# Local attention of a hybrid encoder with both key heads in one unit

## The edit

Branch B's two key heads of one block of queries are handled together, so that layer and block give one unit instead of two. The scores of a unit fill two whole banks of 512 columns, the row statistics have eight columns, and the sinks are laid out in another order, by four small loads in place of two. A unit turns into two banks and fills one bank of values. The slots of all stages are renumbered: the first unit starts a slot later and the index scores of the second block (matmuls and their drain) a slot sooner. In VectorE's steps, the softmax now stands ahead of branch D's low part. The diff, cut:

```diff
-ATTN = [("B", 0, 0), ("B", 0, 1), ("B", 1, 0), ("B", 1, 1), ("C", 0, 0), ("C", 0, 1)]
+ATTN = [("B", 0), ("B", 1), ("C", 0), ("C", 1)]
 def turned_blocks(i):
-    return 1 if ATTN[i][0] == "B" else ATTN[i][2] + 1
+    return 2 if ATTN[i][0] == "B" else ATTN[i][1] + 1
...
-PE_AT = {"latT": 5, "TI": 5, "kv": 7, "wT": 9, "TK": 8, "idx0": 10, "TQ": 11, "idx1": 14, "TC": 15, "TJ": 16,
+PE_AT = {"latT": 5, "TI": 5, "kv": 7, "wT": 9, "TK": 8, "idx0": 10, "TQ": 11, "idx1": 13, "TC": 16, "TJ": 17,
          "spatial": 12, "mixed": 12, "yaT": 13, "ydT": 14}
-S_AT = [13, 15, 17, 19, 23, 25]
-T_AT = [15, 17, 19, 21, 25, 27]
-Y_AT = [17, 19, 21, 23, 26, 28]
+S_AT = [14, 18, 23, 25]
+T_AT = [16, 20, 25, 27]
+Y_AT = [18, 23, 26, 28]
 INDEXED_AT = (12, 15)
...
-             (("yaT",), 3), (("S", 0, 0), 0), (("S", 0, 1), 1), (("idx", 1, 0), 0), (("idx", 1, 1), 1),
-             (("ydT", 0), 2), (("ydT", 1), 3), (("TC",), 3)]
+             (("yaT",), 3), (("idx", 1, 0), 0), (("idx", 1, 1), 1), (("S", 0, 0), 0), (("S", 0, 1), 1),
+             (("ydT", 0), 2), (("ydT", 1), 3), (("TC",), 0)]
...
-N_PARAMS = 15
+N_PARAMS = 17
...
-                    *((sinks[HD * a:HD * a + HD], b_sinks[l].rearrange("(k a o) -> a k o", k=2, a=2)[a].partition_broadcast(HD))
-                      for a in range(2)),
+                    *((sinks[HD * a:HD * a + HD, o],
+                       b_sinks[l].rearrange("(k a o) -> a o k", k=2, a=2)[a, o].partition_broadcast(HD))
+                      for a in range(2) for o in range(2)),
...
-                        for cc in range(2):
-                            h, n = 2 * odd + cc, chunk_keys(tb, cc)
-                            e = nc.scalar.activation(probs[:, h, 0:n], mix[:, bank, cc * P:cc * P + n], ACT.Exp,
+                        for part in range(4):
+                            h, n = 4 * odd + part, chunk_keys(tb, part % 2)
+                            e = nc.scalar.activation(weights_b[:, h, 0:n], mix[:, bank, part * P:part * P + n], ACT.Exp,
                                                      scale=SCALE, bias=row[:, 1, h:h + 1], accum_out=row[:, 4, h:h + 1])
...
-                    s_in = mix[:, first:first + 2, 0:2 * P].rearrange("p o (c k) -> p o c k", c=2)
+                    s_in = mix[:, first:first + 2, :].rearrange("p o (x k) -> p (o x) k", k=P)
...
+                elif tb == 0:
+                    parts = [(weights_b[:, cc::2, 0:chunk_keys(tb, cc)], factor[:, cc::2]) for cc in range(2)]
                 else:
-                    n = 2 * CHUNK if m == "B" else keys(tb)
-                    parts = [(probs[:, :, 0:n], row[:, 6, :])]
+                    parts = [(weights_b, factor)]
...
                     if s == INDEXED_AT[tb]:
                         index_scores(l, tb)
+                for i in range(len(ATTN)):
+                    if s == T_AT[i] - 1:
+                        softmax_out(l, i)
+                for i in range(len(ATTN)):
+                    if s == S_AT[i]:
+                        softmax_in(l, i)
                 if s == PE_AT["ydT"]:
                     dve.wait_ge(*y_hi.nth(l, 2))
...
-                for i, (m, kv, tb) in enumerate(ATTN):
-                    if s == T_AT[i] - 1:
-                        softmax_out(l, i)
-                for i in range(len(ATTN)):
-                    if s == S_AT[i]:
-                        softmax_in(l, i)
                 if s == PE_AT["yaT"]:
...
                             for h in range(4):
-                                n = chunk_keys(tb, h % 2) if m == "B" else P
-                                ins = nc.tensor.transpose(mix[0:n, bank, h * P:(h + 1) * P],
-                                                          probs[:, h, k * P:k * P + n], ident[:])
+                                if m == "B":
+                                    n = chunk_keys(tb, h % 2)
+                                    src = weights_b[:, 4 * (h // 2) + 2 * k + h % 2, 0:n]
+                                else:
+                                    n, src = P, probs[:, h, k * P:(k + 1) * P]
+                                ins = nc.tensor.transpose(mix[0:n, bank, h * P:(h + 1) * P], src, ident[:])
```

More of the change, by code:

```diff
@@ L154, in mixer_uses @@
              (("TQ", 0), 2), (("TQ", 1), 3), (("spatial",), 1), (("mixed",), 2),
-             (("yaT",), 3), (("S", 0, 0), 0), (("S", 0, 1), 1), (("idx", 1, 0), 0), (("idx", 1, 1), 1),
-             (("ydT", 0), 2), (("ydT", 1), 3), (("TC",), 3)]
-    for i, (m, _, tb) in enumerate(ATTN):
+             (("yaT",), 3), (("idx", 1, 0), 0), (("idx", 1, 1), 1), (("S", 0, 0), 0), (("S", 0, 1), 1),
+             (("ydT", 0), 2), (("ydT", 1), 3), (("TC",), 0)]
+    for i, (m, tb) in enumerate(ATTN):
         if i + 1 < len(ATTN):
@@ L204 @@
            22: (1, 5, 7), 23: (1, 7, 8)}
-DVE_STEPS = 132
+DVE_STEPS = 122
 class Signal:
@@ L260, in trunk_kernel @@
         top8 = sb("top8", [P, 8])
-        row = sb("row", [P, 8, 4])
+        row = sb("row", [P, 8, 8])
         za = probs_t[:].rearrange("p t h q -> p t (h q)")
@@ L462, in chunked_queries @@
             return qk_t[:, 3 + 2 * kv:5 + 2 * kv, :].rearrange("p a t -> p (a t)")
+        weights_b = probs[:].rearrange("p h (a k) -> p (h a) k", a=2)
         def chunk_keys(tb, cc):
@@ L837, in exps @@
             def exps(l, i):
-                _, _, tb = ATTN[i]
+                _, tb = ATTN[i]
                 act.wait_ge(*row_max.nth(l, i + 1))
@@ L856, in exps, with y_high @@
                 e.then_inc(exp_ready.sem, 1)
-            def y_high(l, dst, scale, *use, n=None):
+            def y_high(l, dst, scale, *use, k=2, n=N):
                 act.wait_ge(*mix_is_full(l, *use))
-                src = mix[:, mix_bank(*use), :] if n is None else mix[:, mix_bank(*use), 0:n]
-                return nc.scalar.activation(dst, src.rearrange("p (k t) -> p k t", k=2), ACT.Copy, scale=scale)
+                src = mix[:, mix_bank(*use), 0:n]
+                return nc.scalar.activation(dst, src.rearrange("p (k t) -> p k t", k=k), ACT.Copy, scale=scale)
             def steps(l, s):
@@ L936, in steps @@
                     if s == Y_AT[i]:
-                        if i == 4:
+                        if i == 2:
                             act.wait_ge(*main_is_full(l, "out", "A", 1, 1))
-                        hi, k0 = Y[m][0], 2 * kv if m == "B" else 0
-                        y_high(l, hi[:, k0:k0 + 2, tok(tb)], 1.0, "Y", i, n=2 * P).then_inc(y_hi.sem, 1)
+                        k = 4 if m == "B" else 2
+                        y_high(l, Y[m][0][:, 0:k, tok(tb)], 1.0, "Y", i, k=k, n=k * P).then_inc(y_hi.sem, 1)
                 if s == WO:
@@ L1192, in softmax_in @@
             def softmax_in(l, i):
-                m, kv, tb = ATTN[i]
+                m, tb = ATTN[i]
+                heads = 8 if m == "B" else 4
                 for odd in range(2):
@@ L1198, in softmax_in @@
                     first = mix_bank("S", i, 0)
-                    s_in = mix[:, first:first + 2, 0:2 * P].rearrange("p o (c k) -> p o c k", c=2)
-                    r0, r1, r2 = (row[:, k, :].rearrange("p (o c) -> p o c", o=2) for k in range(3))
-                    sink = sinks[:, kv, :].unsqueeze(2).to_broadcast([P, 2, 2])
-                    step(l, nc.vector.tensor_reduce(r0, s_in, AX_X, ALU.max))
+                    s_in = mix[:, first:first + 2, :].rearrange("p o (x k) -> p (o x) k", k=P)
+                    r0, r1, r2 = (row[:, k, :].rearrange("p (x c) -> p x c", c=2) for k in range(3))
+                    sink = sinks[:].rearrange("p o k -> p (o k)").unsqueeze(2).to_broadcast([P, 4, 2])
+                    step(l, nc.vector.tensor_reduce(row[:, 0, :], s_in, AX_X, ALU.max))
                     step(l, nc.vector.scalar_tensor_tensor(out=r0, in0=r0, scalar=SCALE, in1=sink,
@@ L1215, in softmax_in @@
                     dve.wait_ge(*mix_is_drained(l, "S", i, odd))
-                step(l, nc.vector.tensor_reduce(row[:, 0, :], logits[:, :, 0:keys(tb)], AX_X, ALU.max))
-                nc.vector.tensor_scalar(row[:, 1, :], row[:, 0, :], -SCALE, None, ALU.mult
+                step(l, nc.vector.tensor_reduce(row[:, 0, 0:heads], logits[:, :, 0:keys(tb)], AX_X, ALU.max))
+                nc.vector.tensor_scalar(row[:, 1, 0:heads], row[:, 0, 0:heads], -SCALE, None, ALU.mult
                                         ).then_inc(row_max.sem, 1)
             def softmax_out(l, i):
-                m, kv, tb = ATTN[i]
-                total = row[:, 4, :]
+                m, tb = ATTN[i]
+                heads = 8 if m == "B" else 4
+                total, factor = row[:, 4, 0:heads], row[:, 6, 0:heads]
                 if m == "B":
@@ L1229, in softmax_out @@
                     dve.wait_ge(*exp_ready.nth(l, tb + 1))
-                step(l, nc.vector.reciprocal(row[:, 6, :], total))
-                if m == "B" and tb == 0:
-                    parts = [(probs[:, cc::2, 0:chunk_keys(tb, cc)], row[:, 6, cc::2]) for cc in range(2)]
-                else:
```

(56 more changed lines are left out.)

## What the kernel has to compute

```
def _swa_sink_mixer(q, k, v, q_gain, k_gain, sinks, cos, sin):
    ...
    kb, vb = band(kc), band(vc)          # this chunk of keys and the one before
    ...
    scores = jnp.einsum('bcqhgd,bckhd->bchgqk', qc, kb).astype(jnp.float32) * (HEAD_DIM ** -0.5)
    scores = jnp.where(valid[None, :, None, None, None, :], scores, -jnp.inf)
    sink = sinks.astype(jnp.float32).reshape(B_KV_HEADS, groups)[None, None, :, :, None, None]
    m = jnp.maximum(jnp.max(scores, axis=-1, keepdims=True), sink)
    p = jnp.exp(scores - m)
    probs = (p / (jnp.sum(p, axis=-1, keepdims=True) + jnp.exp(sink - m))).astype(dt)
    out = jnp.einsum('bchgqk,bckhd->bcqhgd', probs, vb)
```

## The kernel as it stood

| | before |
|---|---|
| median of three runs | 815.37 us |
| profiled execution: its time, its span | 815.81 us, 814.0 us |
| TensorE matmuls busy | 805.4 us, 99% |
| VectorE busy | 560.1 us, 69% |
| ScalarE busy | 405.3 us, 50% |
| 100 to 120 us: TensorE, VectorE, ScalarE busy | 20.00, 18.04, 11.29 us |
| granted TensorE clock, mean | 0.996 |
| chain that ended last: TensorE, issue of loads | 95%, 3% |

### One profiled run, no edit

The page is one execution under the profiler, slowest core; times in us unless marked ns, Lnnn a source line. Parts: engine busy times, 40 slices in busy tenths (PEclk is TensorE's granted clock), DMA queues, the critical chain, the costliest instruction groups (busy, mean ns, idle before and its releaser), DMA issues.

```text
span 814.0 us, 10244 instructions
## 1 busy us (share of the span) xinstructions
PE 805.4 (99%) x3868; PEld 659.2 (81%) x3868; DVE 560.1 (69%) x844; ACT 405.3 (50%) x558; POOL 52.8 (6%) x103
## 2 busy tenths in 40 slices
PE   7999999999999999999999999999999999999998
PEld 6888777878888888888888887787788888888886
DVE  6898789876576554565568887898675754565443
ACT  6866556454274434444366654755543543444431
POOL 5750000000000000000004100000000000000000
PEclk8999999999999999999999999999999999999999
DMA  8644536635466564665663625474446555666541
GB/s 300 215 147 145 173 135 207 207 127 188 135 223 201 177 191 158 207 205 184 177 218 120 230 82 182 133 252 158 155 155 206 180 183 165 209 196 195 167 155 52
DMA packets 98672, 144.38 MB, mean 177 GB/s; under 512 B 11064, under 2 KB 62016, under 8 KB 98624
## 3 DMA queue, kind: packets, MB, share of 16 engines
q1 hardware_dynamic: 98352, 143.73, 54.2%
q10 hardware_dynamic: 272, 0.00, 0.0%
HBM read 142.54 MB, written 1.05 MB: 176 GB/s over the span
## 4 chain that ended last, share of the span: by engine, by line
PE 95%; SPq 3%; DMA 1%; DVE 0%; ACT 0%; issue 0%; DVEq 0%
PE big L1504 20%; PE big L1508 19%; PE big L1507 19%; PE mix L1508 10%; PE mix L1504 10%; PE mix L1507 10%; SPq L581 2%; PE mix L1873 1%; PE mix L1548 1%; PE mix L1639 1%; DMA w_raw<-in_w_in 1%; PE mix L1572 1%; SPq L526 1%; PE mix L1560 1%; PE mix L1592 1%; PE mix L1625 1%
## 5 line engine op out<-in xcount | busy, mean ns | idle before, releaser
L731 ACT ACTIVATE w_hi<-w_raw 128x2048 fp32r<-128x2048 f32 (+3 forms) x142 | 256.6, 1814 | 163.2 <-DMA w_raw<-in_w_gate_up 88.3
L1032 DVE TENSOR_TENSOR w_lo<-w_raw,w_hi 128x2048 fp32r<-128x2048 f32 (+3 forms) x142 | 306.1, 2172 | 32.9 <-ACT w_hi L731 31.8
L1504 PE MATMUL big<-w_hi,act_hi 128*128 128x512 f32 (+2 forms) x476 | 185.6, 390 | 0.3 <-DVE w_lo L1032 0.3
L1507 PE MATMUL big<-w_lo,act_hi 128*128 128x512 f32 (+2 forms) x476 | 181.7, 382 | 0.0
L1508 PE MATMUL big<-w_hi,act_lo 128*128 128x512 f32 (+2 forms) x476 | 181.6, 382 | 0.0
L1504 PE MATMUL mix<-w_hi,act_hi 128*128 128x512 f32 x352 | 137.5, 391 | 0.0
L1508 PE MATMUL mix<-w_hi,act_lo 128*128 128x512 f32 x352 | 137.2, 390 | 0.0
L1507 PE MATMUL mix<-w_lo,act_hi 128*128 128x512 f32 x352 | 137.1, 389 | 0.0
L1504 PEld LDWEIGHTS big<-w_hi,act_hi 128*128 128x128 f32 x476 | 89.5, 188 | 20.1 <-issue 2.1
L1291 DVE TENSOR_TENSOR y_h_lo<-mix,y_h_hi 128x256 fp32r<-128x256 f32 x44 | 16.6, 419 | 127.4 <-ACT y_h_hi L950 127.4
L1508 PEld LDWEIGHTS big<-w_hi,act_lo 128*128 128x128 f32 x476 | 89.5, 188 | 17.2
(11 more groups left out here) (207 smaller groups left out, 717.2 us busy)
## 6 DMA issues: line engine op xcount, KB each, us to landing
w_raw<-in_w_in SPq DMA_DIRECT2D x44, 1024.0 KB, 5.1
w_raw<-in_w_gate_up SPq DMA_DIRECT2D x88, 512.0 KB, 4.8
w_raw<-in_w_down SPq DMA_DIRECT2D x22, 1024.0 KB, 4.9
w_raw<-in_w_o SPq DMA_DIRECT2D x8, 1024.0 KB, 5.0
w_raw<-in_b_w_out SPq DMA_DIRECT2D x4, 1024.0 KB, 5.9
w_raw<-in_w_in SPq DMA_DIRECT2D x3, 904.0 KB, 4.9
w_raw<-in_w_in SPq DMA_DIRECT2D x4, 512.0 KB, 4.3
w_raw<-in_a_w_out SPq DMA_DIRECT2D x4, 512.0 KB, 3.5
```

Source lines behind the costliest of these rows:

```text
L731: nc.scalar.activation(high(u)[:, a:b], arrived(u)[:, a:b], ACT.Copy).then_inc(hi_ready, 1)
L1032: nc.vector.tensor_tensor(low(u)[:, a:b], arrived(u)[:, a:b], high(u)[:, a:b].bitcast(F32), ALU.subtract).then_inc(lo_ready, 1)
L1504: ins = nc.tensor.matmul(dst[:, 0:w], xh, wh, start=first and n == 0, stop=False)
L1507: nc.tensor.matmul(dst[:, 0:w], xh, wl, start=False, stop=False)
```

## Timing with the edit

The edit cost 0.68% of the run time.

The changed kernel takes 820.26 us (median of 4 runs, 820.07 to 821.8) against 815.59 us for the kernel before, measured again beside it: a ratio of 1.0068, 95% interval 1.0056 to 1.008. It is slower by about 4.7 us, beyond the upper end of the forecast range.

What follows compares the result with a forecast made beforehand. TensorE was taken to bound the kernel. 815.4 - 1.3 (groups) + 1.2 (start) + 2 (waits) = 817.3 us, lowered to 816.7 us since VectorE may be further ahead; range 813.0 to 819.2 us.

Steps and rivals of the forecast that it cites:

- TensorE bounds the kernel and waits for nothing: Where the change acts, TensorE sets the time; from 37 us on it waits for nothing, at 37 us for 0.3 us.
- Bigger groups save 0.6 to 0.7 us per layer: Attention's matmuls and transposes on TensorE, same number in half as many groups: 1.3 us saved in all.
- two pairs at 0.3 us: Transposes on TensorE: two pairs of four-transpose groups per layer become groups of eight, each pair giving back 0.3 us.
- one interruption at 0.2 us: Weight stream on TensorE: one interruption fewer per layer, priced at about 0.2 us.
- the strongest way to the other side: VectorE in time, 1.5 us saved per layer, extra issues hidden: about 812.8 us; faster by over 0.2% had chance 0.22.
- Two more parameter loads cost 1.2 us at the start: Two more sink loads ahead of the weight load at 25.48 us add about 1.2 us, nearly all exposed.
- A wait of about 1 us in each layer at the first turn: Slot 16: TensorE waits for the first unit's softmax product on VectorE, behind the index scores; 2 us in all.
- its gain ahead of that slot, put at 1.7 us: VectorE gains about 1.7 us in slot 14, so the second block's index scores end near 105.8 us.

## Afterwards

### Why the prediction failed

The changed kernel is slower by 4.7 us (820.26 against 815.59 us) for two reasons, the larger of which is a new wait: TensorE comes to the turn (the transposes) of branch B's first unit in slot 16 before VectorE has finished that unit's softmax, and stands for 2.08 us in the first layer and 1.79 us in the second. With nothing changed but the order of two jobs on VectorE, the softmax ahead of the second block's index scores, the kernel took 816.08 us, 0.8 us over the kernel before. The second reason is the place of the tiles in SBUF, which the larger row statistics move by 128 bytes per partition: the old kernel with nothing but 128 bytes left unused there took 817.47 instead of 815.27 us, and the changed kernel with its tiles put back 816.6 us. With both removed the change took 812.96 us and is a gain of 2.3 us, ratio 0.9975.

The prediction failed in two of its terms: it put the wait at about 1 us per layer, where it was 2.08 and 1.79 us, and it put the place of the tiles at nothing, where it cost 2.2 us in the old kernel. Neither error alone takes the time out of the range of 813.0 to 819.2 us: with only one of the two losses in place the changed kernel took 816.08 and 816.6 us.

The table compares the profiled executions matmul by matmul: the start of the same weight matmul in another kernel minus that in the kernel before, counted from the first matmul, and how much this difference grew in each stretch (us; times of the kernel before, from its first matmul).

| stretch | changed kernel | kernel before, tiles 128 bytes further | changed, order and tiles mended |
|---|---|---|---|
| 81 to 150, mixers of layer 0 | +1.26 | +0.06 | -1.39 |
| 150 to 416, rest of layer 0, into layer 1 | +1.08 | +1.03 | -0.29 |
| 416 to 473, projections of layer 1 | +0.01 | +0.03 | 0.00 |
| 473 to 550, mixers of layer 1 | +0.65 | +0.08 | -1.43 |
| 550 to 805, rest of layer 1 | +1.24 | +1.26 | -0.02 |

The wait lies in the first and fourth rows; the tiles cost in the second and fifth, where most matmuls run that load their stationary operand from the moved tiles y_h_hi and y_h_lo, and cost nothing where only act_hi and act_lo are loaded, which lie ahead of the row statistics and did not move. The change's own gain is 1.4 us per layer. In the stretch of layer 0 the wait of 2.08 us hides it: between the changed kernel and the one with the order mended the difference there is 2.50 us. Of these, 2.24 us arise at the turn, the wait of 2.08 us and 1.03 instead of 0.87 us for the eight transposes in the chain; the rest lies elsewhere in the stretch.

- *TensorE bounds the kernel and waits for nothing.* Right. For that reason each new wait and each nanosecond per matmul came through in full.
- *Bigger groups save 0.6 to 0.7 us per layer.* Right in kind, but the gain was twice that, 1.4 us. The transposes were priced too high and the rest too low: two pairs at 0.3 us and one interruption at 0.2 us come to 0.8 us already, and scores and value products were given no figure. The chains show, for the turns of layer 0, in the kernel before and then in the one with order and tiles mended:

```profile
100.52 0.44 PE mix L1639 x4
...
114.30 0.59 PE mix L1639 x4
...
127.03 0.56 PE mix L1639 x4
...
139.27 0.58 PE mix L1639 x4
```

```profile
105.36 0.87 PE mix L1655 x8
...
131.36 0.87 PE mix L1655 x8
```

  That is 2.17 against 1.74 us, a gain of 0.43. Branch B's scores went from four groups of 0.65 us to two of 1.09 us, a gain of 0.42, and its value products from 2.64 to 2.49 us, a gain of 0.15. About 0.4 us is left for the rest, in which the mixers interrupt the weight stream seven times instead of eight between slots 13 and 23. What the prediction named as the strongest way to the other side, VectorE in time for the turn and 1.5 us saved per layer, at about 812.8 us (its own terms add up to 812.4), is what the kernel with both losses removed came to, 812.96 us.
- *Two more parameter loads cost 1.2 us at the start.* The time to issue them was right, 2.69 us for four sink loads against 1.39 us for two; that it delays TensorE as much was not seen, and remains open. The weight load behind them was issued 1.69 us later, but its transfer took 5.50 instead of 7.20 us and it landed within 0.02 us of the same moment; TensorE went on at 37.06 us against 37.08 us. The issue time was on the chain, but taking it as a fixed price assumed that the transfer behind it does not get shorter. The Trainium skill, "Perfetto Trace Analysis", in "DMA Instruction — HWDGE (DVE, Sync)", says that the issue record does not contain the movement of the data; this trace agrees, as the issue came later and the landing did not. But this is one execution of each. ScalarE starts on this load's data at 31.1 and 32.7 us in the two profiled kernels with two sink loads, and between 31.8 and 32.8 us in the four with four, so a price below about 1 us could hide in the spread.
- *A wait of about 1 us in each layer at the first turn.* Right mechanism, half the size: 2.08 and 1.79 us. TensorE came at 106.04 us, 0.2 us sooner than forecast. VectorE ended at 108.02 us, 0.7 us later than forecast. Most of that is its gain ahead of that slot, put at 1.7 us: the index scores' three long steps began at 104.63 instead of 105.77 us, 1.1 us sooner. The softmax behind them took 1.7 instead of 1.5 us. Read from the trace, and not tried in a run, the moved index scores themselves took the missing gain. In the step before, their drain now stands ahead of branch A's part on ScalarE, and VectorE waits for that part:

```profile
87.10 1.06 ACT L819 ACTIVATE logits<-mix 128x512 f32<-128x512 f32 x2
88.05 0.69 ACT L838 ACTIVATE gates<-big,rs_half 128x512 f32<-128x512 f32 x1
88.62 0.61 ACT L865 ACTIVATE y_ac_hi<-mix 128x512 fp32r<-128x512 f32 x1
...
89.26 0.69 DVE L1251 SCALAR_TENSOR_TENSOR y_ac_lo<-mix,y_ac_hi 128x512 fp32r<-128x512 f32 x1 [1.74 <-ACT y_ac_hi L865]
```

  In these lines of the changed kernel's timeline VectorE is idle for 1.74 us, a gap ahead of its maxima and the first unit's reduction. The prediction's sum came to 817.3 us, and 816.7 us was forecast in the hope that VectorE would be further ahead; it was further behind.
- *Left out: where the tiles lie.* The enlarged row statistics were seen as eight columns in place of four, not as a shift of every tile behind them. It was worth 2.2 us in the old kernel by the medians, and 2.5 us in its trace from 81 us on. In the changed kernel putting the tiles back gave 3.7 us with the wait in place and 3.1 us without it; the spread of the start is in these figures.

The errors work against each other: the wait was 1.9 us longer than forecast in the two layers, the tiles cost 2.2 us, and the groups gave 1.5 us more. Put into the prediction's sum of 817.3 us, these make 819.9 us, with its 1.2 us for the start left in, against 820.26 us measured.

That the wait could be lifted by order alone has its reason in VectorE's queue: all that the softmax's last steps take from ScalarE was there by 100.12 us, the last exponential having begun at 99.62 us, yet their product started at 106.99 us behind the merges, a low part and the index scores. The Trainium skill, "TensorE: Matmul & The Clock Gate", in "Architectural detail: the array is 16× 32×32, not 1× 128×128", calls the queues of ScalarE and VectorE strictly first in, first out; the trace agrees, with 7.4 us between these two starts.

What stays open: why the place of these tiles matters to TensorE, why the late weight load at the start was moved faster, and what the two extra loads cost. None of these was tried further.

### What to carry to other kernels

When a stage is put into fewer, larger units on an engine that never waits, reckon for the first unit when its last input leaves the slowest engine, and order that engine's queue by who is waited for: here one swap was worth 4.2 us, or 3.6 us with the tiles mended. When a tile grows, allocate it behind the others or keep its old room, so that a change of one stage does not move the operands of all the rest, and compare the same matmuls before and after to see it. Before a load's longer issue is booked as a cost, look whether its landing moves.

### What was not expected of the hardware

A shift of 128 bytes per partition made matmuls slower whose stationary operand is loaded from the shifted tiles y_h_hi and y_h_lo: 233.3 instead of 229.3 ns from one to the next, in all three kernels with the shift, and back at 229.3 ns in both changed kernels with the old place. Only this one shift was measured. Matmuls on act_hi and act_lo, whose tiles lie ahead of the row statistics and did not move, stayed between 227.2 and 227.8 ns throughout, on the mean of each tile. The instructions that load the stationary operand show the same median of 188 ns in either place, so the loss is seen only in the distances. At the 81 us mark the profiled executions of the five other kernels stand between 1.45 us earlier and 0.16 us later than that of the kernel before, so spans of single executions are compared here from that mark on.
